# Last pair of heads of a dilated attention: three early products of the output projection, their inputs and their weight parts in another order

## The diff under test

In the last stage the early products begin at step 4 and no longer at step 7, and each stands ahead of the step's attention work and no longer behind it; three of them are left after step 21 and no longer six. ScalarE and VectorE convert the inputs and the weight parts in a new order. The first weight part's high part is made in the stage before.

```diff
                 for m in range(22):
-                    between(m)
-                    if m >= 7:
+                    if m >= 4:
                         early_product()
                         at += 1
+                    between(m)
                 while at < 3 * (KT - 1):
                     early_product()
                     at += 1
```

ScalarE (`act_dilated`; `swap_in`, `w_hi_part` and `value_tile` do nothing in the last stage):

```diff
             if attending:
                 act_root_rows(e, tp, e.tp, rows_dilated)
+            out_tile(0, 1, 2)
             w_hi_part(3)
             if attending:
                 values_turned(2)
-            out_part(0)
-            out_tile(0)
+            out_tile(3)
+            out_part(1)
             swap_in(0, 0)
             w_hi_part(4)
             exp(0)
-            out_tile(1, 2)
+            out_tile(4)
             swap_in(0, 1)
             w_hi_part(5)
             exp(1)
             turned(0, 0)
-            out_tile(3)
+            out_tile(5)
             value_tile(0)
             turned(0, 1)
-            out_tile(4)
+            out_tile(6)
             w_hi_part(6)
             turned(0, 2)
-            out_tile(5)
             exp(2)
             turned(1, 0)
-            out_tile(6)
-            out_part(1)
             w_hi_part(7)
             swap_in(1, 0)
             turned(1, 1)
             turned(1, 2)
+            out_part(2)
             exp(3)
             turned(2, 0)
             swap_in(1, 1)
             w_hi_part(8)
             turned(2, 1)
-            out_part(2)
             turned(2, 2)
...
             values_turned(1)
+            if last:
+                act_w_hi(e, 0, D)
             w_hi_part(13)
```

VectorE (`dve_dilated`; `rope`, `keep_sums`, `w_lo_part` and `value_tile` do nothing in the last stage):

```diff
+            out_part(0)
             if attending:
                 for g in range(3):
...
             w_lo_part(3)
-            out_part(0)
-            mask(0)
+            out_tile(0, 1)
+            mask(0, 0)
+            out_tile(2)
+            mask(0, 1)
             rope(0, 0)
             w_lo_part(4)
-            out_tile(0)
+            out_tile(3)
             mask(1, 0)
             weigh(0)
-            out_tile(1)
+            out_tile(4)
             mask(1, 1)
             w_lo_part(5)
             rope(0, 1)
             keep_sums(0)
             value_tile()
-            out_tile(2)
+            out_tile(5)
+            out_part(1)
             weigh(1)
-            out_tile(3)
+            out_tile(6)
             mask(2)
             w_lo_part(6)
-            out_tile(4, 5)
             weigh(2)
-            out_tile(6)
-            out_part(1)
+            out_part(2)
             mask(3)
             w_lo_part(7)
             rope(1, 0)
             weigh(3)
-            out_part(2)
             out_part(3)
```

## The program it belongs to

```python
def dilated_mixer(u, w_qkv, q_gain, k_gain, w_o):
    b, s, _ = u.shape
    qkv = (u @ w_qkv).reshape(b, s, N_DIL, 3, N_HEADS, HEAD_DIM)
    outs, lses = [], []
    for g in range(N_DIL):
        q = rope(rms_norm(qkv[:, :, g, 0], q_gain[g]))
        k = rope(rms_norm(qkv[:, :, g, 1], k_gain[g]))
        o, lse = dilated_attention(q, k, qkv[:, :, g, 2], DIL_WINDOWS[g], DIL_RATES[g])
        outs.append(o.astype(jnp.float32))
        lses.append(lse)
    w = jax.nn.softmax(jnp.stack(lses, axis=0), axis=0)
    o = jnp.sum(w[..., None] * jnp.stack(outs, axis=0), axis=0).astype(u.dtype)
    return o.reshape(b, s, N_HEADS * HEAD_DIM) @ w_o
```

## The kernel as it stood

| | |
|---|---|
| Time, median of 3 runs | 3722.81 us (3721.57 to 3722.85) |
| The profiled execution's own time | 3722.46 us |
| Its span | 3720.7 us |
| TensorE busy | 3565.3 us, 96% of the span |
| VectorE busy | 1940.1 us, 52% |
| ScalarE busy | 1437.7 us, 39% |
| Chain that ended last, TensorE's share | 88% |
| Chain that ended last, VectorE's share | 5% |
| Chain that ended last, ScalarE's share | 3% |

### One profiled run, no edit

One profiled execution on the slowest core, in us unless ns is written; L12 is line 12 of the kernel. 1 busy time (PEld: TensorE's weight loads), 2 busy tenths in 40 slices (PEclk: granted clock), 3 DMA queues, 4 the chain that ended last, 5 costly groups with the idle time before them and its releaser, 6 DMA issues.

```text
span 3720.7 us, 49072 instructions
## 1 busy us (share of the span) xinstructions
PE 3565.3 (96%) x18820; PEld 2867.8 (77%) x18820; DVE 1940.1 (52%) x3907; ACT 1437.7 (39%) x2560; POOL 107.8 (3%) x183
## 2 busy tenths in 40 slices
PE   7989999999999999999999999999899998899999
PEld 6779986878888888666667678888788886678887
DVE  6777665565565555555555553334433346754333
ACT  4342133432232222556666543223322235853222
POOL 0000010011001100000000000000000000000000
PEclk9999999999999999999999999999899999999999
DMA  5200045145534554111111122222223220012222
GB/s 215 97 1 1 3 180 225 69 153 203 189 133 147 186 183 147 68 52 52 69 52 69 63 78 85 97 93 88 92 79 107 82 108 1 2 46 91 91 96 74
DMA packets 47153, 359.74 MB, mean 97 GB/s; under 512 B 5216, under 2 KB 5472, under 8 KB 28128
## 3 DMA queue, kind: packets, MB, share of 16 engines
q1 hardware_dynamic: 23472, 269.38, 19.9%
q0 software_dynamic: 23472, 87.50, 6.8%
HBM read 354.76 MB, written 2.10 MB: 96 GB/s over the span
## 4 chain that ended last, share of the span: by engine, by line
PE 88%; DVE 5%; ACT 3%; issue 2%; PEld 1%; DMA 1%; DVEq 0%; ACTq 0%; PEldq 0%; SPq 0%; POOL 0%; POOLq 0%
PE bank L850 23%; PE bank L856 23%; PE bank L855 23%; PE bank L1791 5%; PE bank L2146 1%; PE bank L2170 1%; PE bank L2158 1%; PE bank L2679 1%; PE bank L2646 1%; PE bank L812 1%; PE bank L830 1%; DVE w_lo_sb L1292 1%; PE bank L2668 1%; PE bank L991 1%; ACT w_hi_sb L1115 1%
## 5 line engine op out<-in xcount | busy, mean ns | idle before, releaser
L850 PE MATMUL bank<-x_hi_sb,w_hi_sb 128*128 128x512 f32 x2936 | 1172.4, 399 | 40.3 <-DVE x_lo_sb L1434 18.1
L856 PE MATMUL bank<-x_hi_sb,w_lo_sb 128*128 128x512 f32 x2936 | 1147.8, 391 | 0.0
L855 PE MATMUL bank<-x_lo_sb,w_hi_sb 128*128 128x512 f32 x2936 | 1147.8, 391 | 0.0
L850 PEld LDWEIGHTS bank<-x_hi_sb,w_hi_sb 128*128 128x128 f32 x2936 | 553.3, 188 | 208.7 <-issue 82.0
L1115 ACT ACTIVATE w_hi_sb<-slab_sb 128x1024 fp32r<-128x1024 f32 (+2 forms) x555 | 508.4, 937 | 512.2 <-PE bank L850 318.0
L1292 DVE TENSOR_TENSOR w_lo_sb<-slab_sb,w_hi_sb 128x1024 fp32r<-128x1024 f32 (+2 forms) x555 | 581.9, 1078 | 190.0 <-ACT w_hi_sb L1115 175.8
L856 PEld LDWEIGHTS bank<-x_hi_sb,w_lo_sb 128*128 128x128 f32 x2936 | 553.0, 188 | 119.2
L855 PEld LDWEIGHTS bank<-x_lo_sb,w_hi_sb 128*128 128x128 f32 x2936 | 553.8, 189 | 108.9 <-issue 0.8
L1458 DVE TENSOR_TENSOR hid_sb<-silu_gate_sb,bank 128x512 f32<-128x512 f32 x110 | 75.6, 687 | 589.2 <-PE bank L856 589.2
L850 PE MATMUL bank<-hid_hi_sb,w_hi_sb 128*128 128x512 f32 x880 | 342.8, 389 | 0.0
L855 PE MATMUL bank<-hid_lo_sb,w_hi_sb 128*128 128x512 f32 x880 | 342.3, 389 | 0.0
(11 more groups left out here) (376 smaller groups left out, 3659.4 us busy)
## 6 DMA issues: line engine op xcount, KB each, us to landing
slab_sb<-weights SPq DMA_DIRECT2D x79, 2048.0 KB, 7.8
keep_sb<-ada POOLq DMA_DIRECT2D x137, 512.0 KB, 4.5
slab_sb<-weights SPq DMA_DIRECT2D x44, 1536.0 KB, 6.5
slab_sb<-weights SPq DMA_DIRECT2D x20, 1280.0 KB, 5.9
tables_sb<-ada POOLq DMA_DIRECT2D x12, 512.0 KB, 6.0
work_sb<-ada POOLq DMA_DIRECT2D x11, 512.0 KB, 7.9
h_sb<-x SPq DMA_DIRECT2D x4, 512.0 KB, 7.2
out<-h_sb SPq DMA_DIRECT2D x8, 256.0 KB, 2.6
```

Source lines behind the costliest of these rows:

```text
L850: mm = pe.matmul(out, w_hi[p][:, w], hi, start=first, stop=False)
L855: pe.matmul(out, w_hi[p][:, w], lo, start=False, stop=False)
L856: return pe.matmul(out, w_lo[p][:, w], hi, start=False, stop=last)
```

## Timing with the edit

Change in run time: +0.16%.

The changed kernel takes 3726.23 us (median of 20 runs, 3723.53 to 3731.52); the kernel before takes 3721.45 us beside it (20 runs, 3713.07 to 3726.82). The ratio over all runs is 1.0016 with a 95% interval of 1.0010 to 1.0022, and the quotient of the two medians is 1.0013: slower by 4.8 us between the medians, clear of the noise, with the ratio inside the 0.2% that the prediction called "within". The profiled execution of after has a span of 3724.3 us.

The account below looks back on a forecast made before the run. TensorE was taken as bound by the VectorE and ScalarE chain until the fourth block's second scores, then by its own work. Terms -1.5 + 3.8 + 3.1 - 2.8 = +2.6 us, plus 1.6 for the clock, gave 3727 us (3721 to 3733, 8 in 10).

Parts of the forecast that it names:

- within: Whole kernel: time changes by no more than 0.2%, chance 0.86, against faster 0.02 and slower 0.12.
- The two waits: Last pair's stage: new waits at the second block's weigh, 3.8 us lost, and at the fourth mask, 3.1 us lost.
- the moved products: Four products of 0.69 us move ahead of the fourth block's second scores, taking 2.8 us off the end.
- The path: Last pair's stage: TensorE follows mask, exp, weigh, mask until the fourth block's second scores, then is bound by its own work.
- First mask about 1.5 us sooner: Stage head: VectorE makes the first weight part while it waits, and the first mask comes about 1.5 us sooner.
- Loss of 3.8 us at the second block's weigh: Input 5 and weight part 1 converted before weigh: exp to weigh about 5.1 us, 2.2 before; estimated loss 3.8.
- Loss of 3.1 us at the fourth mask: Fourth mask stands behind weight part 2, whose high part follows block 1's last turned copy: some 3.1 us net loss.
- The clock, put at 1.6 us: TensorE idles about 4 us before input 5, and steps after that may run at half clock: 1.6 us added.
- the remaining dozen steps: Rival: idle time keeps the clock at half there, each step about 1 us longer, 3738 us; slower beyond 0.2%, chance 0.12.
- the waits shorter than forecast: Rival: half clock ends early and the new waits are shorter than read, giving 3720 us; no separate chance given.
- a product ahead of the next scores: At the second block's weigh: with input 6, part of the estimated 3.8 us loss; no size of its own.

Follow-up runs that it names:

- weight part 2 late: Changed kernel with one edit: VectorE makes weight part 2 behind the fourth mask, not ahead of it; 3722.11 us, ratio to before 1.0004.
- both edits: Changed kernel with inputs 5 and 6 ahead of the second exp on ScalarE and weight part 2 behind the fourth mask on VectorE; 3716.57 us, ratio 0.9990.

## Looking back

### Why the prediction was right

The main cause: the change put conversions of VectorE ahead of links of the chain mask, exp, weigh, mask (mask and weigh run on VectorE, exp on ScalarE), while their high parts come late on ScalarE. Input 5 and weight part 1 stood ahead of the second block's weigh, behind exp and a turned copy on ScalarE; weight part 2 stood ahead of the fourth mask, behind the last turned copy of block 1. They cost 4.6 and 3.6 us of the stage, and the rest of the change gave back 2.7 us. With both taken out of the way, and everything else of the change kept, the kernel takes 3716.57 us, 0.1% under the kernel before (ratio 0.9990, 0.9981 to 0.9999), where the change as made takes 0.16% more (1.0016, 1.0010 to 1.0022).

The prediction was 3727 us, 4.2 us over the 3722.81 us known then; measured were 3726.23 us, 4.8 us over the 3721.45 us of before in the larger set. The two waits and the moved products were foreseen where they came; that the total lies so near is partly luck, as the clock and the sum below show. Point by point:

- **The path: that TensorE follows the chain of VectorE and ScalarE until the fourth block's second scores, and is bound by its own work from there on.** Right. In both runs with weight part 2 put behind the fourth mask, the time from those scores to the low part of input 7 was 18.2 us, against 21.04 before; the difference of 2.8 us is four products less after the scores, as forecast (four of 0.69 us each).
- **First mask about 1.5 us sooner.** It came 1.15 us sooner (6.29 us into the stage, 7.44 before); with TensorE's loop put back it came at 6.30 us, so this gain does not come from TensorE's order. The second mask came 2.37 us sooner. The 1.2 us between came with the clock, which was already full there: the first block's second scores took 0.71 us where they had taken 1.23, and the scores after them 1.13 where they had taken 2.08. This gain is not certain: in the run with only weight part 2 put behind the fourth mask, whose code is the same up to there, the clock stayed at half longer and the second mask came at 13.85 us, no sooner than before (13.63).
- **Loss of 3.8 us at the second block's weigh.** 4.6 us were measured (13.54 us from the second mask to the third, 8.92 before). The row of operations was read rightly: exp to weigh is 5.14 us, forecast about 5.1. What was too small is the step from weigh to the third mask, for which the 3.8 us leave 0.9 more than before, and which took 1.66 more (3.33 us, 1.67 before): VectorE waited a second time, 1.57 us, for the high part of input 6. ScalarE makes it after another turned copy, and on TensorE the transposes for that copy now stand behind the product of input 5, which was waiting itself. With TensorE's loop put back this second wait was gone (1.67 us); with inputs 5 and 6 converted ahead of exp the whole 4.6 us were.
- **Loss of 3.1 us at the fourth mask.** 3.6 us were measured (13.04 us from the third mask to the fourth, 9.43 before). When only that weight part was put behind the mask, it fell to 8.07 us, below the 9.43 of before, because no conversion then stands between weigh and the fourth mask (1.07 us from one to the other, 3.11 before). The wait itself is thus worth 5.0 us, and the 3.6 are what is left of it net of that gain.
- **The clock, put at 1.6 us.** The prediction expected TensorE to stand idle about 4 us for input 5, and the steps after that to run at half clock. The idle time was 3.17 us, and the steps after it did run at half clock (0.51 around it), but in the changed kernel the clock had fallen before: the product of input 4, ahead of that wait, already took 0.79 us (0.50 at full clock). Of the two runs without that wait the clock fell there in one, with both conversions out of the way, and stayed full in the other, with inputs 5 and 6 alone converted ahead of exp; what the wait does to the clock is left open. The loss that the rows do show came behind the other wait, at the fourth mask, where the prediction named none. After the 4.61 us in which TensorE stood idle there, the granted clock was 0.50 for 5.4 us (1.2 GHz, 2.4 GHz being full), and the time from the fourth block's second scores to input 7 was 20.69 us where the two runs without that idle time show 18.2: 2.5 us lost. So 2.8 us of moved work brought 0.35 us. The same 4.61 us of idle time cost 1.5 us in the run with inputs 5 and 6 converted ahead of exp (19.68 us). The Trainium skill, TensorE: Matmul & The Clock Gate, section Part 1, has a table of two states of the array's clock, at these two rates, and puts the lower one after idle time; the rows at 0.50 after this wait, and at 1.00 in the run with weight part 2 late, agree. Less the 1.2 us that the clock gave at the head, the 2.5 us come to +1.3; that this is near 1.6 is luck.
- **The rivals.** The half clock did not last through the remaining dozen steps, which would have given 3738 us; it was full again by 2163 us. Nor were the waits shorter than forecast, which would have given 3720 us. A rival cause, which the prediction weighed only as a product ahead of the next scores, is TensorE's new order. It is not what made the kernel slower: with that loop alone put back the kernel took 3727.77 us, and its stage 62.9 us where the changed one has 60.1. It added only the second wait told above.

In sum the stage's terms were forecast as -1.5, +3.8, +3.1, -2.8 and +1.6, and measured as -2.4, +4.6, +3.6, -2.8 and +2.5: each sign right, the errors partly cancelling, the clock's cost at another place than forecast, 5.5 us in the trace for 4.2. The -2.4 holds the 1.2 us of the clock at the head.

### What to carry to other kernels

When work is moved forward in one engine's order, follow its input back through the other engine's order: a conversion on VectorE is as early as the ScalarE instruction that feeds it, and everything behind it in VectorE's order waits too. A filler is free only where its input is ready before the gap opens; moving two high parts ahead of one exp turned 4.6 us of loss into none (8.91 us from the second mask to the third, 8.92 before the change). The order of the third engine counts too: a product that waits holds back the transposes behind it, and with them the copy that the next high part stands behind (1.57 us here). And idle time of TensorE in such a chain can be paid twice, as a wait and as half clock on the work behind it: 4.61 us of it cost 1.5 to 2.5 us more here.

### What the runs showed that was not expected

The spans can't be set beside each other to a few microseconds. Code that is the same in all six kernels took a different time from execution to execution: the first transposes of the dilated attention start between 1577.0 us (changed) and 1583.2 us (before), and from the low part of input 7 to the end of the span it is 1542.95 us (both edits) to 1545.97 us (changed). That is as much as the change is worth, which is why the time of the stage, and not the span, was read. The clock at the head of the stage also differs between executions: in two kernels that are the same up to the second mask, changed and with weight part 2 late, the mask came at 11.26 and at 13.85 us. So a stage time of one trace is good to about 2.5 us here. The two edits that took the conversions out of the way shortened it by 5.6 and 4.6 us; the 2.8 us between TensorE's new order and its old one is too near that spread to be called a gain.
